# Sample states moved as whole states of 1 MB in two buffers, instead of halves in four

### What is the reference?

```python
# ssd_scan, per sample sequence (one chunk of 8 tokens):
y_off = einsum("bctgn,bcgrpn,bctgr->bctgrp", cc, states_in, exp(da_cs))   # reads the old state
states = einsum("bcsgn,bcsgr,bcsgrp->bcgrpn", bc, decay_states, xdt)      # the tokens' contribution
...
new_state = exp(sum of dt * a) * old_state + states                      # written back
...
# ssd_mixer: y = (y + d_skip * xs) * silu(z), group norm; gate group: gelu(u) * (tril(W_s) v_norm + b)
mix = concat([gate_out, ssm_out]) @ w_out
```

### What was edited?

One buffer holds a whole state of 1 MB, and there are two of them, `sjA` and `sjB`, in the same total memory. The names `sj0` to `sj3` become views of their halves, and all compute on halves stays as it is. One transfer loads a state and one stores it. A load signals both halves at once; the store of a state waits for the adds of its second half, and load `j` waits for store `j - 2`.

```diff
-                   ("sj0", [128, 1024], F32), ("sj1", [128, 1024], F32), ("Btm", [128, 512], BF16),
-                   ("sj2", [128, 1024], F32), ("sj3", [128, 1024], F32),
+                   ("sjA", [128, 2048], F32), ("Btm", [128, 512], BF16),
+                   ("sjB", [128, 2048], F32),
...
+    for r in range(4):
+        GT["B"]["sj%d" % r] = GT["B"]["sj" + "AB"[r // 2]][:, (r % 2) * 1024:(r % 2 + 1) * 1024]
...
-    st_in = [sig("st_in%d" % i) for i in range(4)]
-    st_out = [sig("st_out%d" % i) for i in range(4)]
+    st_in = [sig("st_in%d" % i) for i in range(2)]
+    st_out = [sig("st_out%d" % i) for i in range(2)]
...
         def sjb(n):
-            a.wait_ge(st_in[n % 4].h, st_in[n % 4].of(n))
+            a.wait_ge(st_in[n // 2 % 2].h, st_in[n // 2 % 2].of(n // 2))
...
-            for i in range(4):
-                a.wait_ge(st_out[i].h, st_out[i].of(28 + i))
+            for i in range(2):
+                a.wait_ge(st_out[i].h, st_out[i].of(14 + i))
...
-        for n in range(34):
-            j, hf = n // 2, n % 2
-            if n < 32:
-                if n >= 4:
-                    s.wait_ge(st_out[n % 4].h, st_out[n % 4].of(n - 4))
-                s.dma_start(out=t["sj%d" % (n % 4)][:, :], in_=sstT[j, :, hf * 1024:(hf + 1) * 1024]
-                            ).then_inc(st_in[n % 4].h, st_in[n % 4].dma(n))
-            if n >= 2:
-                m = n - 2
-                s.wait_ge(de.h, de.of("sn", m, 1))
-                s.dma_start(out=o_sst_s[m // 2, :, (m % 2) * 1024:(m % 2 + 1) * 1024], in_=t["sj%d" % (m % 4)][:, :]
-                            ).then_inc(st_out[m % 4].h, st_out[m % 4].dma(m))
+        for j in range(17):
+            if j < 16:
+                if j >= 2:
+                    s.wait_ge(st_out[j % 2].h, st_out[j % 2].of(j - 2))
+                s.dma_start(out=t["sj" + "AB"[j % 2]][:, :], in_=sstT[j, :, :]).then_inc(st_in[j % 2].h, st_in[j % 2].dma(j))
+            if j >= 1:
+                m = j - 1
+                s.wait_ge(de.h, de.of("sn", 2 * m + 1, 1))
+                s.dma_start(out=o_sst_s[m, :, :], in_=t["sj" + "AB"[m % 2]][:, :]).then_inc(st_out[m % 2].h, st_out[m % 2].dma(m))
```

### What did one profiled run look like?

The page is one execution under the profiler, slowest core; times in us unless marked ns, Lnnn a source line. Parts: engine busy times, 40 slices in busy tenths (PEclk is TensorE's granted clock), DMA queues, the critical chain, the costliest instruction groups (busy, mean ns, idle before and its releaser), DMA issues.

```text
span 2788.6 us, 45079 instructions; the slowest of 8 cores (2762.9 to 2788.6 us)
## 1 busy us (share of the span) xinstructions
PE 2353.0 (84%) x15905; PEld 1491.4 (53%) x15905; DVE 1431.4 (51%) x3239; ACT 847.9 (30%) x1459; POOL 487.1 (17%) x532
## 2 busy tenths in 40 slices
PE   0788799988999689967649999799888999999993
PEld 0456687557446455544427644344334777776772
DVE  1678772774238735865432146556101787773003
ACT  1444342552225324542221133232001433332110
POOL 0001100550001203523332212200000111000001
PEclk9899898998999999988869999999999999999996
DMA  6676587336996654348977899998677899776666
GB/s 136 136 153 95 88 142 129 47 59 124 188 168 131 145 112 77 61 127 215 227 184 152 185 169 183 179 165 142 139 125 125 152 173 155 121 120 142 117 118 141
DMA packets 84988, 386.73 MB, mean 139 GB/s; under 512 B 9760, under 2 KB 16416, under 8 KB 56864
## 3 DMA queue, kind: packets, MB, share of 16 engines
q0 software_dynamic: 39888, 268.58, 57.6%
q1 hardware_dynamic: 44880, 115.27, 14.2%
HBM read 609.32 MB, written 43.07 MB: 234 GB/s over the span
## 4 chain that ended last, share of the span: by engine, by line
PE 56%; DMA 18%; DVE 12%; issue 6%; ACT 3%; POOL 2%; SPq 1%; POOLq 1%; DVEq 1%; ACTq 0%; PEldq 0%; PEld 0%
PE psum L843 21%; PE psum L861 11%; PE psum L813 5%; PE psum L448 5%; PE psum L533 5%; DMA t_xr<-xrb 4%; DVE t_cacc L1387 3%; DMA t_wslot<-w_down 3%; PE psum L577 3%; DMA o_sst_s<-t_sj 3%; PE psum L753 2%; DMA t_sj<-sstT 2%; DMA o_cv_p<-t_cvs 2%; DMA t_x1r<-x_A 1%; SPq L2123 1%
## 5 line engine op out<-in xcount | busy, mean ns | idle before, releaser
L843 PE MATMUL psum<-t_h,t_wslot 128*128 128x512 bf16 (+2 forms) x4224 | 702.3, 329 | 25.5 <-DMA t_wslot<-w_up 18.5
L843 PEld LDWEIGHTS psum<-t_h,t_wslot 128*128 128x128 bf16 x4224 | 411.6, 98 | 316.3 <-issue 44.8
L861 PE MATMUL psum<-t_actT,t_wslot 128*128 128x321 bf16 (+1 forms) x2112 | 363.2, 335 | 33.0 <-DMA t_wslot<-w_down 24.4
L861 PEld LDWEIGHTS psum<-t_actT,t_wslot 128*128 128x128 bf16 x2112 | 209.4, 99 | 186.8 <-issue 55.0
L1257 ACT ACTIVATE t_fa<-psum,t_fcw 128x510 f32<-128x510 f32 (+2 forms) x264 | 176.9, 671 | 428.0 <-PE psum L843 316.6
L1387 DVE SCALAR_TENSOR_TENSOR t_cacc<-psum,t_scw,t_cacc 128x257 f32<-128x257 f32 (+6 forms) x468 | 237.1, 516 | 82.3 <-ACT t_cacc L988 50.9
L813 PE MATMUL psum<-t_mix,t_wslot 128*128 128x321 bf16 (+1 forms) x1536 | 259.3, 332 | 10.6 <-DMA t_wslot<-w_out 4.6
L1808 DVE SCALAR_TENSOR_TENSOR t_fa<-psum,t_fcw,t_fa 128x510 f32<-128x510 f32 (+2 forms) x264 | 151.0, 572 | 208.5 <-ACT t_fa L1257 208.4
L813 PEld LDWEIGHTS psum<-t_mix,t_wslot 128*128 128x128 bf16 x1536 | 151.5, 99 | 117.0 <-issue 15.5
L1859 DVE TENSOR_TENSOR t_accf<-t_accf,t_sqf 128x510 f32<-128x510 f32 (+1 forms) x30 | 22.8, 760 | 369.6 <-ACT t_sqf L1280 369.6
L1819 DVE SCALAR_TENSOR_TENSOR t_fa<-psum,t_fcw,t_fa 128x510 f32<-128x510 f32 (+2 forms) x264 | 150.7, 571 | 18.3
(11 more groups left out here) (289 smaller groups left out, 3291.0 us busy)
## 6 DMA issues: line engine op xcount, KB each, us to landing
t_wslot<-w_up POOLq DMA_DIRECT2D x88, 1024.0 KB, 12.8
t_wslot<-w_in POOLq DMA_DIRECT2D x76, 1024.0 KB, 10.1
t_wslot<-w_down POOLq DMA_DIRECT2D x64, 704.0 KB, 8.7
t_wslot<-w_out POOLq DMA_DIRECT2D x32, 1024.0 KB, 11.9
t_wslot<-w_v POOLq DMA_DIRECT2D x16, 1024.0 KB, 10.7
t_sj<-sstT SPq DMA_DIRECT2D x32, 512.0 KB, 7.4
o_sst_s<-t_sj SPq DMA_DIRECT2D x32, 512.0 KB, 9.3
t_xst<-xl SPq DMA_DIRECT2D x16, 512.0 KB, 8.9
```

Of the source, the lines that this page charges most:

```text
L843: o = pe.matmul(bk[:, 0:n], W[:, kk * 128:(kk + 1) * 128], h[:, k, c0:c0 + n], start=(k == 0), stop=(k == 15))
L861: o = pe.matmul(bk[:, 0:n], W[k // 22][:, (k % 22) * 128:(k % 22 + 1) * 128], actT[g][:, k, c0:c0 + n], start=(k == 0), stop=(k == 43))
```

### What were the times without the change?

| what | value |
|---|---|
| median of three runs | 2774.3 us |
| the profiled execution's own time | 2790.36 us |
| its span, slowest core (core 3) | 2788.6 us |
| PE busy | 2353.0 us, 84% |
| DVE busy | 1431.4 us, 51% |
| ACT busy | 847.9 us, 30% |
| POOL busy | 487.1 us, 17% |
| the state loads, 32 of 512 KB, median issue to landing | 7.4 us |
| the state stores, 32 of 512 KB, median issue to landing | 9.3 us |
| share of the chain in these stores, in these loads | 3%, 2% |

### What happened to the run time?

Slower: a run takes 0.59% more time than it did.

| | before | after |
|---|---|---|
| median | 2774.74 us (9 runs) | 2790.58 us (9 runs) |
| ratio | | 1.0059, 95% interval 1.0036 to 1.0081 |
| first state cast to the issue of the last state store, mean of 8 cores | 180.0 us | 199.3 us |
| DMA share, 1350 to 1440 us, slowest core | 0.93 | 0.77 |

The kernel is slower by 0.59%, some 16 us. In some executions the cores of one die show a lower granted clock and take some per cent longer; ratios leave these out, and where a traced execution was such a one, only its other die is read.

What follows compares the result with a forecast made beforehand. The state buffers' round trip was taken to set the pace, its transfers long from sharing the DMA engines. 8 trips cost 8 us, the unsplit ends about 4: 2774 + 12 = 2786 us, range 2756 to 2814 us.

Steps and rivals of the forecast that it cites:

- The round trip of the state buffers: Last part of group B's gating stage: it, not TensorE, sets the pace, 23.5 us store to store for two states.
- one more GpSimd pass of 1.9 us: Compute part of a state's round trip: an added GpSimd pass, part of the growth from 4.8 to 8 us.
- the second half's matmuls behind a gate block: Compute part: these matmuls queue behind a gate projection block, part of the growth from 4.8 to 8 us.
- load 7: State load of 1 MB: 4.8 us undisturbed, times 1.4 for weights beside it, about 6.7, called 7 us.
- compute 8: Compute between a state's load and store: grows from 4.8 us to an estimated 8 us.
- 8 trips: State round trips in the stage: 24.5 us each against 23.5, so 8 trips cost 8 us.
- The 4 us for the two ends: Stage's first load and last compute: no longer split by halves, they add about 4 us.
- The sum: Whole kernel: 12 us added to 2774 us, giving 2786 us.
- The store term: State store: issued some 3 us behind the other buffer's load, waits for its rest, takes about 9.5 us.
- The other side: State transfers: DMA is the limit, 8 KB rows cheaper; trip 21 us, kernel 2754 us; faster by over 0.5%: 0.22.

### Why was the prediction right?

**The outcome.** Forecast were 2786 us and, as the likeliest of three outcomes, slower by over 0.5%. Measured were 2790.6 us and a ratio of 1.0059 (1.0036 to 1.0081). The interval also reaches below 0.5%.

**The main cause, as forecast.** The round trip of the state buffers (load, compute, store, and load again) sets the pace of this stage, and the two halves of a state now go round it together. The early half waits for the late one before it can be loaded again, so the compute part of a trip grew from 5.2 to 8.0 us, the trip from 22.7 to 25.7 us, and the stretch with the states from 180.0 to 199.3 us. What shows it: with loads, casts and stores all by halves again, and only the wait of both loads for both stores left from the change (with SyncE issuing both loads ahead of both stores), the stretch was still 200.7 us and the kernel 1.010 times the time before (1.003 to 1.017). With transfers of 512 KB back to back and the whole-state waits kept, it was 204.1 us. So it is the joint round trip, and not the size of the transfers, that costs. How much of it is the wait and how much SyncE's order of issue was not parted.

**What the longer compute part is made of.** The forecast named one more GpSimd pass of 1.9 us and the second half's matmuls behind a gate block. Both are there. With 12 of that block's 16 matmuls left out, the changed kernel's compute part fell by 1.5 us and its trip by 1.6 us, while the kernel before, cut in the same way, lost 0.3 us a trip. So the block makes 1.3 us of the 3.1 us between the two kernels. Of the remaining 1.8 us the extra GpSimd pass, 1.91 us in the chain of that run, is the reading that fits; it was not removed by itself.

**The terms of the sum.** For the trip of the changed kernel the forecast had load 7, compute 8 and store 9.5 us, 24.5 us in all; measured were 7.05, 7.97 and 9.67 us, and 25.7 us in all. The term that it left out is the hold. A finished state waits while SyncE, which works in order, still waits for the other buffer's store: 2.1 us on one of the two buffers, 1.1 us on average. This was the largest error. The second is what it compared with: 23.5 us, read from the chain of the slowest core. That core's mean trip is indeed 23.7 us, but it is the longest of the eight, whose mean is 22.7 us. So a trip became longer by 3.1 us and not by 1.0 us. One error went the other way: 8 trips were counted where 7 lie between the first cast and the last store. The 4 us for the two ends can be checked in part: the first cast is 0.2 us later, and from the issue of the last load to that of the last store it is 13.2 us instead of 10.7 us. The sum was 12 us, the stretch has 19.3 us and the whole kernel 16 us. The range, 30 us below to 28 us above, was wide enough for all of this.

**Right by luck.** The store term has the right size for a wrong reason. The forecast had each store issued some 3 us behind the other buffer's load and waiting for the rest of it. In the changed kernel one buffer's stores are issued 0.5 us behind that load and take 8.7 us. The other's are issued 5.9 us behind it, when it has all but landed; what they meet is a weight load, issued 1.3 to 1.6 us before them, and they take 10.6 us. The mean happens to be 9.7 us.

**The other side.** The strongest way to a faster kernel was that the DMA engines, busy 0.93 of the stretch, were the true limit, and that rows of 8 KB are moved more cheaply. Something of the second half holds: with twice as many transfers of rows of 4 KB and the same waits the stretch was 4.8 us longer, but the number and the rows were not parted. The first half gives no gain here: in the changed kernel the engines were busy only 0.77 of the stretch and it took longer all the same. Whether 0.93 was close to a limit in the kernel before is not shown, since no run kept its four buffers and eased the DMA engines.

**What my own first explanation had wrong.** It took the hand-over as separate costs, so that giving back half-state stores alone, or half-state loads alone, should have gained 17 to 25 us or 11 to 17 us of the stretch. Measured were stretches of 199.3 us (cores 4 to 7, where the changed kernel has 200.3) and 197.3 us against 199.3 us. A half that is done before its partner gained next to nothing as long as the next load waited for both.

### What carries over to other kernels?

Merging transfers into one saves little (here 4.8 us in 199 us), and merging their buffers joins the round trips: count how many independent buffers go round, and how much compute lies between a load and the store that frees its buffer. If the time between two uses of a buffer sets the pace, compute that is added between load and store is paid for even where no engine and no DMA is full: with 1.5 us of it taken out, the trip fell by 1.6 us. That holds as long as the transfers meet the same things as before: with TensorE's order changed the compute part rose by 3.1 us and the trip still fell by 1.7 us, since load and store became shorter. Count also the time in which a finished buffer waits for the queue that issues its store. Compare the trip as a mean over all cores; the chain of the slowest core shows that core's.

### What did the runs show of the hardware that was not expected?

- A store's time depended here more on when it was issued than on its size. A store of 1 MB took 10.6 us when it was issued 1 to 2 us behind a weight load of GpSimd's queue, and so did one of 512 KB (10.9 us); with TensorE's order changed so that the store was issued 2.8 us ahead of the weight load it took 4.3 us (median of core 4; 4.7 us on average over all cores). The Trainium skill, in "DMA: Bandwidth & Descriptors", under "Issuing engines are not separate DMA queues", says that transfers started by different engines run on the same 16 DMA engines and interleave; the trace agrees: from 1272 to 1440 us the states' queue took 50.4% and the weights' queue 25.6% of the same 16 engines' time in the changed kernel. The same page, under "Anatomy of one DMA — SWDGE (gpsimd) path", gives about 2.0 us plus the bytes at 436 GB/s for transfers of GpSimd's queue, by which an estimate for 1 MB is 4.4 us; the 4.3 us of this store, which is of SyncE's queue, is close to it.
- Since TensorE frees the weight buffer with the same block of matmuls that the second half of a state waits for, the weight load was released just ahead of the same buffer's store in every other state. So one buffer's stores took 10.6 us and the other's 8.7 us, by the means of the changed kernel, and the round trips kept this pattern. It was there before the change too: of the four buffers one was stored 1.3 to 1.6 us behind a weight load, and its stores took 11.5 us.
- With TensorE's order alone changed, the compute part rose by 3.1 us, load and store fell by 3.8 us and the hold by 1.0 us. So the parts of this round trip could not be estimated one by one and added.
- In that run VectorE's product of 128x640 elements, written as bf16, took 0.82 us with GpSimd idle and up to 4.0 us beside GpSimd's decay pass, and a product of 128x512 bf16 elements 0.35 us and 1.99 us. VectorE's adds that read PSUM took 0.68 us in both cases.
- Part of the price of the gate block is TensorE's clock. In the changed kernel the block that the second half waits for ran at a granted clock of 0.50 (1.2 GHz), after TensorE had been busy 1.66 us of 8.8 us, and took 4.47 us; the next block of 16 ran at 1.00 (2.4 GHz) and took 2.35 us. Over all cores the means are 3.54 and 2.45 us, and nearly the same in the kernel before. The stretches on core 1: span, busy of each engine (instructions), PEclk, DMA share, GB/s; and the second block.

```profile
1364.50:1373.30 8.80, 1.66 (x13) 0.97 (x10) 2.38 (x5) 1.25 (x2) 0.07 (x1) 0.76 0.77 234
1376.60:1378.60 2.00, 2.00 (x9) 1.11 (x8) 0.00 (x0) 0.00 (x0) 0.39 (x1) 0.50 0.84 229
1379.80:1382.15 2.35, 2.35 (x19) 1.45 (x16) 2.18 (x5) 0.34 (x1) 0.19 (x1) 1.00 0.90 153
```

```profile
1379.80 2.35 PE L755 MATMUL psum<-t_hB,t_wslot 128*128 128x320 bf16 x16
```
